# Second block: a pair's values and gate projected in the pair's own stage

## The diff under test

A pair's panel of values and gate is now projected in the pair's own stage, steps 0 to 3; pair 7's begins in stage 6 from step 4 and ends in stage 7, step 0. Queries and keys stay where they were; in stage 1 those of pair 3 are spread over all eight steps. The panels of the stream are put in the matching order, and evictions, gate function, panel splits and the splits of the outputs move with them. The core of the diff:

```diff
+def query_key_panel(gi):
+    return 4 if gi == 2 else 2 * gi - 1
+def value_gate_panel(gi):
+    return 15 if gi == GROUPS - 1 else 2 * gi + 2
...
@@ TensorE, producer(l, gi), step(s)
                     if gi == 1 and s == 0:
-                        pieces(p_gv - 1, 1, 4, range(KB))
-                    if s == 0 and not more:
+                        pieces(base + query_key_panel(2), 1, 4, range(KB))
                         pe.wait_ge(hn_in, 2 * G + 1)
                     if s == 2:
                         pe.wait_ge(hn_in, 2 * G + 2)
-                    if not more:
-                        pieces(p_gv, s // 4, (6, 4)[s // 4], quarters[s % 4])
+                    if gi == 1:
+                        pieces(p_qk, s // 4, (6, 4)[s // 4], quarters[s % 4])
                     elif s < 4:
-                        pieces(p_gv, s // 2, (7, 4)[s // 2], halves[s % 2])
+                        pieces(p_vg, s // 2, (7, 4)[s // 2], halves[s % 2])
+                    elif more:
+                        if s == 6:
+                            pe.wait_ge(gate_raw, 7 * l + gi)
+                        pieces(p_qk, s // 2 - 2, (6, 4)[s // 2 - 2], halves[s % 2])
                     else:
+                        if s < 7:
+                            pieces(p_end, 0, 6, range(3 * s - 12, min(3 * s - 9, KB)))
                         if s == 6:
-                            pe.wait_ge(v_in, 7 * l + gi + 1)
-                        pieces(p_qk, s // 2 - 2, (6, 4)[s // 2 - 2], halves[s % 2])
+                            pe.wait_ge(hn_ms, 2 * G + 2)
+                        if s >= 6:
+                            pieces(p_end, 1, 7, range(1) if s == 6 else range(1, 5))
                     if s == 2:
-                        if more:
-                            pe.wait_ge(gate_raw, 7 * l + gi + 1)
+                        if gi > 1:
+                            pe.wait_ge(v_in, 7 * l + gi)
                         mean(0)
@@ TensorE, beside_last(s): stage 7
-                    if s >= 2:
-                        part(p0 + 2 * GROUPS + 1, s // 2 - 1)
-                        pe.wait_ge(y_ready, 8 * l + s - 1)
+                    if s == 0:
+                        pieces(p0 + value_gate_panel(GROUPS - 1), 1, 7, range(5, KB))
+                    if s == 3:
+                        pe.wait_ge(gate_raw, 7 * l + GROUPS - 2)
+                        pe.wait_ge(v_in, 7 * l + GROUPS - 1)
+                    if s >= 3:
+                        i = s - 3
+                        part(p0 + 2 * GROUPS + 1, i // 2)
+                        pe.wait_ge(y_ready, 8 * l + i + 1)
                         for g in range(2):
-                            project(1, g, 1, Y_ORDER[s - 2], s - 2)
+                            project(1, g, 1, Y_ORDER[i], i)
@@ ScalarE, attention_step
-                if here and here.gi + 2 < GROUPS and s == 3:
-                    second_split(here.l, here.gi + 1)
+                if here and not here.memory and not here.last and s == 3:
+                    value_split(here.l, here.gi)
...
-                if here and s == 5 and not here.last:
-                    act.wait_ge(gate_raw, 7 * here.l + here.gi + 1)
-                    gate = y[:, here.gi - 1, :]
+                if here and s == 5 and not here.memory:
+                    act.wait_ge(gate_raw, 7 * here.l + here.gi)
+                    gate = y[:, here.gi - 2, :]
                     act.activation(gate, gate, ACT.Silu).then_inc(g_in, 1)
@@ VectorE, producer
-                    if s == (2 if more else 4):
-                        dve.wait_ge(chunk_ready, 2 * G + 2)
-                        dve.tensor_tensor(y[:, gi - 1, :], ps[:, 7 if more else 6, :], scale2[:], ALU.mult).then_inc(gate_raw, 1)
+                    if s == 2 and gi > 1:
+                        value_in(gi)
...
-                    if s == (4 if more else STEPS - 1):
-                        dve.wait_ge(panel_done, p_gv + 1)
-                        dve.tensor_tensor(hraw[:, 0, :], ps[:, 4, :], scale2[:], ALU.mult).then_inc(v_in, 1)
+                    if s == 4 and gi > 1:
+                        dve.wait_ge(panel_done, p_vg + 1)
+                        dve.tensor_tensor(y[:, gi - 2, :], ps[:, 4, :], scale2[:], ALU.mult).then_inc(gate_raw, 1)
+                    if s == STEPS - 1 and not more:
+                        value_in(gi + 1)
@@ VectorE, stage 7 and the steps behind it
                 def beside_last(s):
-                    if s >= 1:
-                        split_y(s - 1)
+                    if s == 1:
+                        dve.wait_ge(panel_done, p0 + 2 * GROUPS)
+                        dve.tensor_tensor(y[:, GROUPS - 3, :], ps[:, 7, :], scale2[:], ALU.mult).then_inc(gate_raw, 1)
+                    if s >= 2:
+                        split_y(s - 2)
...
-                           lambda s: split_y(KB - 1) if s == 2 else None)
+                           lambda s: split_y(KB - 2 + s // 2) if s in (0, 2) else None)
```

More of the change, by code:

```diff
@@ L142 @@
 Y_ORDER = [6, 7, 0, 1, 2, 3, 4, 5]
+def query_key_panel(gi):
+    return 4 if gi == 2 else 2 * gi - 1
+def value_gate_panel(gi):
+    return 15 if gi == GROUPS - 1 else 2 * gi + 2
+TURNED_AFTER = {7: 2, **{2 * gi + 2: gi for gi in range(3, GROUPS)}}
 def lagged(here, before, s, lag):
@@ L434, in _ @@
                 l, at = divmod(p - BASE2, LAYER2_PANELS)
-                if at % 2 and 2 <= (at - 3) // 2 < GROUPS and l < LAYERS:
+                if l < LAYERS and at in TURNED_AFTER:
                     for j in range(2):
-                        turn(l, (at - 3) // 2, j)
+                        turn(l, TURNED_AFTER[at], j)
             for i in range(KB):
@@ L845, in producer @@
                 G = GROUPS * l + gi + 1
-                p_gv = base + 2 * (gi + 1) + 1
-                p_qk = base + 2 * (gi + 2)
+                p_vg = base + value_gate_panel(gi)
+                p_qk = base + query_key_panel(gi + 2)
+                p_end = base + value_gate_panel(GROUPS - 1)
                 more = gi + 2 < GROUPS
@@ L926, in beside_last @@
                 def beside_last(s):
-                    if s >= 2:
-                        part(p0 + 2 * GROUPS + 1, s // 2 - 1)
-                        pe.wait_ge(y_ready, 8 * l + s - 1)
+                    if s == 0:
[7 more added lines that the diff above has]
+                        pe.wait_ge(y_ready, 8 * l + i + 1)
                         for g in range(2):
-                            project(1, g, 1, Y_ORDER[s - 2], s - 2)
+                            project(1, g, 1, Y_ORDER[i], i)
                 run_stages(l, attention_step, producer, beside_last, tail)
                 project_out(p0 + 2 * GROUPS, 0, lambda i: pe.wait_ge(y_ready, 8 * l + i + 1), Y_ORDER,
-                            (KB - 1, STEPS - 2, 0, 0))
+                            (KB - 1, STEPS - 3, 0, 0))
             pe.wait_ge(ones_ready, 1)
@@ L1207, in query_out @@
                 G = GROUPS * l + gi
-                act.wait_ge(chunk_ready, 2 * G + 1)
+                act.wait_ge(chunk_ready, 2 * GROUPS * l + query_key_panel(gi) + 1)
                 act.activation(sq[:, 0, :], ps[:, 6, :], ACT.Square)
@@ L1215, in key_out @@
             def key_out(l, gi):
-                p = BASE2 + LAYER2_PANELS * l + 2 * gi
+                p = BASE2 + LAYER2_PANELS * l + query_key_panel(gi)
                 act.wait_ge(panel_done, p + 1)
@@ L1222, in key_out, with value_split @@
                 act.activation(sq_hi[:, 1, :], ps[:, 4, :], ACT.Square).then_inc(hn_in, 1)
-                split(p + 2, 0)
-            def second_split(l, gi):
-                p = BASE2 + LAYER2_PANELS * l + 2 * gi + 1
+                split(p + 2, p % 2)
+            def value_split(l, gi):
+                p = BASE2 + LAYER2_PANELS * l + value_gate_panel(gi)
                 act.wait_ge(panel_done, p + 1)
-                split(p + 2, 1)
+                split(p + 2, p % 2)
             def attention_step(here, before, s, produce):
@@ L1271, in attention_step @@
                     key_out(here.l, here.gi + 1)
-                if here and here.last and s == 0:
-                    second_split(here.l, here.gi)
+                if here and here.last and s == 1:
+                    value_split(here.l, here.gi)
                 if here and not here.memory and s == 4:
@@ L1713, in producer, with value_in @@
                 G = GROUPS * l + gi + 1
-                p_gv = BASE2 + LAYER2_PANELS * l + 2 * (gi + 1) + 1
+                p_vg = BASE2 + LAYER2_PANELS * l + value_gate_panel(gi)
                 more = gi + 2 < GROUPS
+                def value_in(g):
+                    dve.wait_ge(chunk_ready, 2 * GROUPS * l + value_gate_panel(g) + 1)
+                    dve.tensor_tensor(hraw[:, 0, :], ps[:, 7 if g == gi else 6, :], scale2[:], ALU.mult).then_inc(v_in, 1)
                 def rotate(j):
@@ L1899, in weight_stream @@
         put(blocks(w[:, 3072:3584], 2 * P))
+        at_panel = {}
         for branch in range(2):
```

(5 more changed lines are left out.)

## What the kernel has to compute

```python
def hybrid_layer(x, mem, norm_g, w_in, w_out, mem_norm_g, w_mem_kv, qk_g):
    h = rms_norm(x, norm_g)
    proj = jnp.einsum('btd,de->bte', h, w_in)
    a_q, a_k, a_v, a_g, b_q, b_k, b_v, b_g, m_q, m_g = jnp.split(proj, cuts, axis=-1)
    qa = rope(rms_norm(to_heads(a_q, N_HEADS_MOBA), qk_g[0]))
    ka = rope(rms_norm(to_heads(a_k, N_HEADS_MOBA), qk_g[1]))
    oa = from_heads(moba_attention(qa, ka, to_heads(a_v, N_HEADS_MOBA)))
    ...   # ob likewise with dilated_attention, om with memory_attention
    y = jnp.concatenate([oa * silu(a_g), ob * silu(b_g), om * silu(m_g)], axis=-1)
    return x + jnp.einsum('bte,ed->btd', y, w_out)
```

## Where the time went without the edit

| | before |
|---|---|
| median of 3 runs | 2484.48 us (2484.45 to 2485.24) |
| the profiled execution, its own time | 2483.88 us |
| its span | 2482.1 us |
| granted TensorE clock, mean | 0.997 |
| TensorE matmul busy | 2426.2 us (98%) |
| VectorE busy | 1180.7 us (48%) |
| ScalarE busy | 1008.5 us (41%) |
| GpSimd busy | 1120.9 us (45%) |

### One profiled run, no edit

How to read it: one execution, slowest core, us unless ns; L and a number is a source line. 1 busy time by engine, 2 the same in 40 slices (tenths; PEclk the granted TensorE clock), 3 DMA queues, 4 the chain that set the end, 5 groups by cost and what they waited for, 6 DMA issues and landing times.

```text
span 2482.1 us, 30097 instructions
## 1 busy us (share of the span) xinstructions
PE 2426.2 (98%) x10934; PEld 1918.8 (77%) x10934; DVE 1180.7 (48%) x1805; ACT 1008.5 (41%) x1545; POOL 1120.9 (45%) x828
## 2 busy tenths in 40 slices
PE   9999999999999999999999999999999998999988
PEld 7888888668888888888888678888887676776756
DVE  6444116665555105555025655555036655466552
ACT  5333223554222124222132553222235877457872
POOL 5455445334554444554445335545444232343333
PEclk9999999999999999999999999999999999999999
DMA  4222223113222222222223122222233221132212
GB/s 175 102 86 100 102 97 123 69 54 117 86 100 101 97 90 102 94 92 102 102 85 130 63 79 87 99 101 93 93 136 97 78 85 64 68 110 65 85 64 85
DMA packets 37529, 233.18 MB, mean 94 GB/s; under 512 B 5184, under 2 KB 5312, under 8 KB 10816
## 3 DMA queue, kind: packets, MB, share of 16 engines
q1 hardware_dynamic: 36000, 226.51, 26.4%
q10 hardware_dynamic: 1440, 5.45, 0.6%
HBM read 223.55 MB, written 2.10 MB: 91 GB/s over the span
## 4 chain that ended last, share of the span: by engine, by line
issue 57%; POOL 42%; POOLq 1%
POOL w_lo L452 42%; POOLq L446 0%; POOLq L450 0%; POOLq L217 0%; POOLq L452 0%; POOLq L1940 0%
## 5 line engine op out<-in xcount | busy, mean ns | idle before, releaser
L452 POOL TENSOR_TENSOR w_lo<-raw,w_hi 128x512 fp32r<-128x512 f32 x824 | 1120.7, 1392 | 1360.6 <-ACT w_hi L959 1360.5
L460 PE MATMUL ps<-h_hi,w_hi 128*128 128x512 f32 x2304 | 918.5, 399 | 13.6 <-DVE h_lo L1382 8.8
L462 PE MATMUL ps<-h_hi,w_lo 128*128 128x512 f32 x2304 | 899.4, 390 | 0.0
L461 PE MATMUL ps<-h_lo,w_hi 128*128 128x512 f32 x2304 | 898.5, 390 | 0.0
L959 ACT ACTIVATE w_hi<-raw 128x1024 fp32r<-128x1024 f32 x412 | 413.7, 1053 | 1171.3 <-PE ps L462 1164.7
L460 PEld LDWEIGHTS ps<-h_hi,w_hi 128*128 128x128 f32 x2304 | 433.4, 188 | 118.7 <-issue 16.1
L462 PEld LDWEIGHTS ps<-h_hi,w_lo 128*128 128x128 f32 x2304 | 433.3, 188 | 92.7
L461 PEld LDWEIGHTS ps<-h_lo,w_hi 128*128 128x128 f32 x2304 | 434.0, 188 | 90.9 <-issue 4.3
L460 PE MATMUL ps<-hid_hi,w_hi 128*128 128x512 f32 x704 | 273.9, 389 | 0.0
L461 PE MATMUL ps<-hid_lo,w_hi 128*128 128x512 f32 x704 | 273.9, 389 | 0.0
L462 PE MATMUL ps<-hid_hi,w_lo 128*128 128x512 f32 x704 | 273.9, 389 | 0.0
(11 more groups left out here) (242 smaller groups left out, 2034.6 us busy)
## 6 DMA issues: line engine op xcount, KB each, us to landing
raw<-in_stream SPq DMA_DIRECT2D x206, 1024.0 KB, 4.8
hraw<-xs SPq DMA_DIRECT2D x96, 64.0 KB, 2.0
x_sb<-in_x SPq DMA_DIRECT2D x4, 512.0 KB, 8.2
out_x<-x_sb SPq DMA_DIRECT2D x8, 256.0 KB, 2.7
mem_sb<-in_mem ACTq DMA_DIRECT2D x1, 1024.0 KB, 4.8
rec_sb<-in_recip ACTq DMA_DIRECT2D x2, 512.0 KB, 4.2
memn<-in_mem ACTq DMA_DIRECT2D x1, 1024.0 KB, 5.2
dist_sb<-in_dist ACTq DMA_DIRECT2D x2, 448.0 KB, 3.0
```

The costliest lines, as they stand in the source:

```text
L452: gp.tensor_tensor(w_lo[:, s, c], raw[:, s, c], w_hi[:, s, c].bitcast(F32), ALU.subtract).then_inc(lo_split, 1)
L460: pe.matmul(dst, l_hi, r_hi, start=first, stop=False)
L461: pe.matmul(dst, l_hi, r_lo, start=False, stop=False)
L462: return pe.matmul(dst, l_lo, r_hi, start=False, stop=last)
```

## Expected

The prediction took TensorE to bound the second block's stages, so only idle time could change. Per layer -5.9 + 2.7 + 2.1 = -1.1 us, over two layers -2.2 us, gave 2482.5 us, range 2474 to 2492.

## Measured

The kernel now needs 0.56% more time.

| | before | after |
|---|---|---|
| median of 6 runs | 2484.59 us (2482.37 to 2485.68) | 2499.35 us (2496.14 to 2499.70) |
| ratio | | 1.0056, 95% interval 1.0046 to 1.0066 |
| the profiled execution, its own time | 2483.88 us | 2496.14 us |
| its span | 2482.1 us | 2494.3 us |
| granted TensorE clock, mean | 0.997 | 0.994 |

The kernel became slower by 14.8 us. The profiled execution after is the shortest of the six, so its trace accounts for 12.2 us. The same stretches as in the earlier trace rows, then, of the kernel after; the first line is the memory stage of layer 1, the other four are stages 1, 5, 6 and 7 of layer 2 (the last one up to the transposes behind it). The columns are those of the earlier trace rows.

A forecast was written before the change was run, and what follows sets the result against it.

The forecast's parts named there:

- TensorE bounds the stages: Second block: TensorE sets the stages' length, busy 31.74 of 32.43 us in the fifth stage of its second layer.
- The memory stage falls from 43.4 to 37.5 us: Memory stage, 40 units to 24: the VectorE and ScalarE chain will not follow TensorE's 32.2 us; saves 5.9 of 11.2 us.
- The sixth stage grows by 2.7 us, to 30.3 us: Sixth stage, 16 units to 29: idle time of 4.65 us absorbs work, so 13 units costing 9.1 us add only 2.7 us.
- The seventh stage and the two units behind it cost 2.1 us, and the split wait moves with both ends: Layer's end: one unit more and two at the output projection cost 2.1 us; the 2.83 us split-output wait stays.
- Sum -1.1 us per layer, if idle time falls: Whole layer: -5.9 + 2.7 + 2.1 = -1.1 us; two layers -2.2 us, no change within 0.2%.
- The way to slower: Memory stage falls only to 40 us, clock near 0.94 costs 2.4 us more: +3.8 us per layer, 2492 us; slower 0.24.

## Review

### Why the prediction was wrong

The main cause of the 14.8 us is that the 16 units (three matmuls of a 128-row block each) taken per layer from the memory stage had cost next to nothing there, as VectorE and ScalarE pace that stage. What they left was mostly idle time and a lower clock, while stages 6 and 7 became longer. From the first memory stage on, the trace after is 12.0 us longer. TensorE's idle time grew by 9.7 us in the two memory stages and by 3.2 us at the ends of the layers and fell by only 4.8 us in the sixth stages, 7.9 us in all with the stages between; the other 4.1 us are the same matmuls at a lower clock. With those 16 units' worth of matmuls put back into the changed kernel's memory stage, 21.8 us of TensorE work over two layers, the kernel took 2499.73 us against 2499.35 us. With 11 of the 16 left out of the memory stage of the kernel before, it took 2488.52 us against 2484.92 us: longer, with 15 us of work less. At the other end the moved matmuls' own time is the smaller part: with 11 of the 16 left out of the changed kernel's stages 6 and 7, again 15 us of work, it took 2495.38 us, 4.0 us less.

Point by point, as the prediction put it:

- *TensorE bounds the stages.* Right for stages 2 to 5 (TensorE 97 to 99% busy, before and after). It failed for the memory stage as soon as work left it. TensorE's wait for the exponentials grew from 3.1 to 14.0 us over the second block.
- *The memory stage falls from 43.4 to 37.5 us.* This is the step that failed: it fell to 40.33 and 41.87 us. The mechanism, the chain over VectorE and ScalarE, was named, but mis-sized, and the clock was left out of the sum. From the trace of before, 40 units took 43.4 us with 3.5 us idle; 24 units would take 43.4 - 3.5 - 10.9 = 29.0 us without idle time. After, layer 1 idled 8.4 us, and the remaining 2.9 us of 40.33 are matmuls at the lower clock (granted 0.92); layer 2 idled 8.2 us and lost 4.6 us so (0.88). ScalarE loads its function table anew, for 1.28 us, whenever it changes between the exponentials and the gate function or the root of the norm. That these loads stand on the chain was shown by leaving out four of them per layer in this stage: 2487.79 us, memory stages of 36.24 and 36.59 us. The stage's length follows the loads more than the units. With seven loads 40 units took 43.4 us, and 29 units 44.1 us (the thinned kernel before). With five loads 24 units took 40.3 to 43.2 us (four traces), and 40 units' worth of matmuls 42.5 and 42.7 us. With one load 24 units took 36.2 and 36.6 us. The change itself moved two loads out of the stage, so even the 3.1 and 1.5 us saved there need not come from the units.
- *The sixth stage grows by 2.7 us, to 30.3 us.* It grew by 3.5 and 4.2 us, to 31.74 and 31.78 us: mis-sized by 1.4 us, which lies in its idle time of 2.1 us, 1.8 of it one wait for scaled probabilities. In layer 2 its busy time grew by 6.75 us and its idle time fell by only 2.6 us, from 4.65. With nine units fewer there and two fewer in stage 7 the kernel gained only 4.0 us, not 15, as that one wait grew to 5.2 us; units there are not at full price either.
- *The seventh stage and the two units behind it cost 2.1 us, and the split wait moves with both ends.* It cost 6.3 and 3.1 us. The wait for the split outputs did move, but it grew from 2.8 to 4.2 us in each layer: six matmuls of a projection stood ahead of it before, and none after. In layer 1 some 2.4 us more are matmuls at a lower clock (granted 0.97 after, 1.00 before). And the prediction missed that the last pair's gate function now stands in stage 7 with two table loads: the wait at the stage's end rose from 0.3 to 1.7 us, and with that function a copy the kernel took 2496.02 us, 3.3 us less.
- *Sum -1.1 us per layer, if idle time falls.* The trace has +6.0 us per layer, and idle time rose. Against the prediction the memory stage saved 2.8 and 4.4 us too little, the sixth stage cost 0.8 and 1.5 us more, the end of the layer 4.2 and 1.0 us more; the stages between differ by less than 0.7 us.

The way to slower that the prediction did name, a memory stage of 40 us plus 2.4 us for a clock near 0.94 and 2492 us in all, is the nearest to what came. The stage's 40.33 and 41.87 us have the lower clock in them already and so are a little shorter than its 42.4 us; the time went past it by the sixth stages and the ends of the layers, which it priced no higher than the sum did.

A table load takes 1.28 us in the trace. It starts within 0.02 us of the end of the operation before it (2246.75 + 0.58 to 2247.34), and the function behind it starts 1.29 to 1.30 us after the load's start (2243.36 to 2244.65 and 2247.34 to 2248.64). On these changes, the Trainium skill's page "ScalarE: Activation LUTs", section "What ACT_TABLE_LOAD costs", gives about 2.66 us for a switch, a load of 1.28 us and a drain. The load agrees with the rows; the drain does not show in them, and the measurement decides. Of TensorE's clock the trace shows matmuls of 512 columns 0.23 or 0.43 us apart, and the wider spacing is found behind waits of TensorE. On the clock, the Trainium skill's page "TensorE: Matmul & The Clock Gate", section "What's actually happening", has two levels, 1.2 GHz when idle and 2.4 GHz when busy. The trace agrees with that.

What stays open: the trace lays 7.7 us on the sixth stages and 9.3 us on the ends of the layers, and the runs isolate only the gate function (3.3 us) and the moved matmuls themselves (4.0 us with 11 of 16 left out). The longer wait for the split outputs (1.4 us per layer) is read from the traces and not isolated. In the sixth stage neither thinning steps 0 to 3 (8 units, 3.9 us less in all, the stage no shorter) nor thinning the pieces of pair 7 brought it back to the 28 us of before. Two reasons are seen: the wait for the scaled probabilities behind ScalarE's table load (5.2 us with pair 7 thinned), and the eviction of the pair's own values ahead of step 2's mean (2.6 us with steps 0 to 3 thinned). A stage's length in one trace is also partly luck: with only the memory stage of the kernel before thinned, the ends of its layers, whose code is unchanged, took 109.37 and 62.52 us against 107.13 and 64.79 us, though 171.9 us together in both. Nor was an order tried that keeps the memory stage as it was and fills the end with other work.

### What to carry to other kernels

A stage in which TensorE is busy 92% of the time can still be paced by another engine's chain: add up that chain at the thinner load before counting on a single microsecond from work that moves out. Price moved work at both ends, and prefer to leave work where it is if doubling it there costs nothing. When a stage alternates between functions of two tables, the table loads on the chain are a better target than the matmuls beside them: here 10.2 us of loads were worth 11.6 us, part of it through the clock, and 21.8 us of matmuls 0.4 us. Count the loads, too, when a function moves from one stage to another.

### What the runs showed of the hardware

Taking work from TensorE made this kernel slower. In the kernel before, thinned by 15 us of matmuls, the granted clock of the memory stages fell from 1.00 to 0.88 and 0.92, and the stages grew from 43.4 to 44.1 us: 5.6 us more idle time and some 2.6 us of lower clock per stage outweighed 7.5 us of work. Conversely, with the idle time filled by doubled matmuls the granted clock was 1.00 in both memory stages of the changed kernel, against 0.92 and 0.88.
